# First norms in a two-block float32 kernel: high and low parts written by ScalarE and VectorE, squares summed one unit later

## What was changed

ScalarE writes the high parts of the scaled x straight into `a0`, and VectorE writes the low parts with one operation of its own for each tile. The squares of the first four pairs of tiles are made and added by GpSimd, those of the last four are made by ScalarE during the weight splits of unit 1 and added by GpSimd. The matmul that sums them stands after the second chunk of unit 1 instead of after unit 0. In the first stage x comes in four transfers, each ahead of one weight chunk, and the constants, last in the queue, are waited for only ahead of the summing matmul. The second stage has the same change without the transfers. The diff, without the declarations of the new semaphores and field, the lines in `act` that pass `emit` and the squares to `act_split`, and the line that takes `emit` out of `pool_finish`:

```diff
@@ -155,13 +156,13 @@
 
 KINDS = {
     "rwkv": Kind(1, 1), "z": Kind(0, 0, 1), "conv": Kind(3, 1, 1), "acc": Kind(),
-    "resid": Kind(0, 0, 1, 1, 1), "emit": Kind(0, 0, 1, 1, 1), "sumsq": Kind(0, 0, 1, 1),
+    "resid": Kind(0, 0, 1, 1, 1), "emit": Kind(), "sumsq": Kind(0, 0, 1, 1),
     "relu2": Kind(0, 1, 1, 1), "gate": Kind(2, 1, 1), "val": Kind(0, 1, 1, 1),
     "scaled": Kind(), "plain": Kind(), "tok": Kind(), "bias": Kind(0, 1), "sigmoid": Kind(0, 0, 1),
     "glu_gate": Kind(0, 0, 1), "glu_val": Kind(0, 0, 1, 1), "br_attn": Kind(),
     "br_ssm": Kind(0, 1, 1, 1),
 }
-SPLITS = ("resid", "emit", "relu2", "val", "glu_val", "br_ssm")
+SPLITS = ("resid", "relu2", "val", "glu_val", "br_ssm")
 
 
 def at_least(eng, s, value):
@@ -256,7 +262,9 @@
         t = self.total
         ph.base = dict(t)
         ph.k = k
-        if kind != "emit":
+        if kind == "emit":
+            t["emits"] += 1
+        else:
             t["c"] += units * nc_
             t["u"] += units
         for f, a_unit in k.counts().items():
@@ -319,12 +328,15 @@
             last = ph
         self.act_finish(eng, last, last.units - 1, (last.base["u"] + last.units - 1) % 2)
 
-    def act_split(self, eng, ph, v, j, emit=None):
+    def act_split(self, eng, ph, v, j, emit=None, squares=None):
         c0 = ph.base["c"]
         for k in range(ph.nc):
+            if squares and k < 2:
+                for pv in (4 + 2 * k, 5 + 2 * k):
+                    self.emit_square(eng, squares, pv)
             if emit:
                 for pv in (2 * k, 2 * k + 1):
-                    self.act_finish(eng, emit, pv, pv % 2)
+                    self.emit_high(eng, emit, pv)
             n = j * ph.nc + k
             slot = (c0 + n) % RING
 
@@ -332,6 +344,53 @@
 
             at_least(eng, self.s_used, (v - j) * ph.nc + (c0 + n - RING + 1))
             eng.activation(self.hi[:, slot, :], self.raw[:, slot, :], ACT.Copy).then_inc(self.s_hi, 1)
+
+    def emitted(self, ph):
+        return ph.after is not None and ph.after.kind == "emit"
+
+    def emit_high(self, eng, ph, pv):
+        if ph.src:
+            ph.src(eng, pv)
+        for i in (2 * pv, 2 * pv + 1):
+            ins = eng.activation(ph.out[:, i, 0, :], tile(self.x, i), ACT.Copy, scale=self.par(ph.g, i))
+        ins.then_inc(self.s_ehigh, 1)
+
+    def emit_square(self, eng, ph, pv):
+        eng.activation(self.square_slot(pv), pair(self.x, pv), ACT.Square).then_inc(self.s_esq, 1)
+
+    def square_slot(self, pv):
+        return (self.th[:, 0], self.th[:, 1], self.ta[:], self.tq[:])[pv % 4]
+
+    def emit_low(self, eng, ph, pv):
+        eng.wait_ge(self.s_ehigh, ph.base["emits"] * KT // 2 + pv + 1)
+        for i in (2 * pv, 2 * pv + 1):
+            ins = eng.scalar_tensor_tensor(out=ph.out[:, i, 1, :], in0=tile(self.x, i), scalar=self.par(ph.g, i),
+                                           in1=ph.out[:, i, 0, :].bitcast(F32), op0=ALU.mult, op1=ALU.subtract)
+        ins.then_inc(self.s_elow, 1)
+
+    def emit_sum(self, eng, ph, spare):
+        e = ph.base["emits"]
+        links = [e * 10]
+
+        def link(ins):
+            links[0] += 1
+            ins.then_inc(self.s_elink, 1)
+            eng.wait_ge(self.s_elink, links[0])
+        at_least(eng, self.s_sum, ph.base["norm"])
+        for pv in range(4):
+            if ph.src:
+                ph.src(eng, pv)
+            xp = pair(self.x, pv)
+            link(eng.tensor_tensor(spare[:] if pv else self.sq[:], xp, xp, ALU.mult))
+            if pv:
+                link(eng.tensor_tensor(self.sq[:], self.sq[:], spare[:], ALU.add))
+        for pv in range(4, 8):
+            eng.wait_ge(self.s_esq, e * 4 + pv - 3)
+            ins = eng.tensor_tensor(self.sq[:], self.sq[:], self.square_slot(pv), ALU.add)
+            if pv < 7:
+                link(ins)
+        ins.then_inc(self.s_esum, 1)
+        eng.wait_ge(self.s_esum, e + 1)
 
     def act_finish(self, eng, ph, v, s):
         k, b, kind = ph.k, ph.base, ph.kind
@@ -339,10 +398,10 @@
             return
         if k.evac:
             eng.wait_ge(self.s_evac, v + (b["evac"] + 1))
-        elif kind != "emit":
+        else:
             eng.wait_ge(self.s_free, v + (b["u"] + 1))
         done = self.s_fin
-        if kind in ("resid", "emit", "sumsq"):
+        if kind in ("resid", "sumsq"):
             at_least(eng, self.s_pool, v + b["pool"])
             if kind == "sumsq":
                 eng.activation(self.tq[:], pair(self.x, v), ACT.Square).then_inc(done, 1)
@@ -368,12 +427,15 @@
             ins.then_inc(done, 1)
 
 
-    def dve(self, eng, phs, aside=None, at=None):
+    def dve(self, eng, phs, aside=None, at=None, emit=None):
         at = at or phs[-1]
         last = None
         for ph in phs:
             def step(v, j, ph=ph, last=last):
                 for k in range(ph.nc):
+                    if emit and ph is phs[0] and isinstance(v, int) and v == 0:
+                        self.emit_low(eng, emit, 2 * k)
+                        self.emit_low(eng, emit, 2 * k + 1)
                     self.split_low(eng, ph, v, j, k)
                 if isinstance(v, int) and v == 1 and aside and ph is at:
                     aside(eng)
@@ -530,7 +592,7 @@
                 if isinstance(v, int) and v == 0 and aside and ph is phs[-1]:
                     aside(eng)
                 self.unit(eng, ph, v, j)
-                if isinstance(v, int) and v == 0 and ph.sum_after:
+                if isinstance(v, int) and v == 0 and ph.sum_after and not self.emitted(ph):
                     self.sum_squares(eng, ph)
             self.loop(eng, ph, step)
 
@@ -543,7 +605,10 @@
             slot = (b["c"] + n) % RING
             eng.wait_ge(self.s_lo, (v - j) * ph.nc + (b["c"] + n + 1))
             if isinstance(v, int) and v == 0 and ph.after:
-                eng.wait_ge(self.s_pool, ph.after.base["pool"] + 2 * (k + 1))
+                if self.emitted(ph):
+                    eng.wait_ge(self.s_elow, ph.after.base["emits"] * KT // 2 + 2 * (k + 1))
+                else:
+                    eng.wait_ge(self.s_pool, ph.after.base["pool"] + 2 * (k + 1))
             for t in range(2):
                 out = self.acc[:, s, t * T:(t + 1) * T]
                 for q in range(CK):
@@ -563,10 +628,17 @@
                         eng.matmul(out, self.hi[:, slot, cols], a[:, 1, :], start=False, stop=False)
                         ins = eng.matmul(out, self.lo[:, slot, cols], a[:, 0, :], start=False, stop=closes)
             ins.then_inc(self.s_used, 1)
+            if isinstance(v, int) and v == 1 and k == 1 and ph.sum_after and self.emitted(ph):
+                self.sum_squares(eng, ph)
 
     def sum_squares(self, eng, ph):
 
-        eng.wait_ge(self.s_pool, ph.base["pool"])
+        if self.emitted(ph):
+            if ph.x_ready:
+                ph.x_ready(eng)
+            eng.wait_ge(self.s_esum, ph.after.base["emits"] + 1)
+        else:
+            eng.wait_ge(self.s_pool, ph.base["pool"])
         at_least(eng, self.s_root, ph.norm - 1)
         for t in range(2):
             ins = eng.matmul(self.work[:, 3, 0:T], self.const("ones"), self.sq[:, t, :],
@@ -2097,6 +2169,7 @@
             ua = alloc(nc, uas, "ua", [P, GA2, T])
             with ExitStack() as rg:
                 s.ring(rg, "_2")
+                spare = alloc(nc, rg, "spare_2", [P, 2, T])
                 clear_pads(nc, s)
                 emit = s.phase("emit", "", KT // 2, 0, 2, None, "emit", out=s.a0, g="norm2_g")
                 pa = s.phase("in_a", "w_in_2", GA2 // 2, 4, 2, s.a0, "bias", out=ua, g="b_in", after=emit,
@@ -2114,12 +2187,11 @@
 
                     @block.vector
                     def _(eng):
-                        s.dve(eng, [pa])
+                        s.dve(eng, [pa], emit=emit)
 
                     @block.gpsimd
                     def _(eng):
-                        for v in range(KT // 2):
-                            s.pool_finish(eng, emit, v, v % 2)
+                        s.emit_sum(eng, emit, spare)
 
                     @block.tensor
                     def _(eng):
@@ -2162,10 +2234,11 @@
 def build(nc, dram, out_dram):
     with ExitStack() as whole:
         s = Stream(nc, whole, dram)
-        s_load = whole.enter_context(nc.semaphore("inputs_loaded"))
+        s_load = [whole.enter_context(nc.semaphore(f"inputs_loaded{i}")) for i in range(4)]
+        s_const = whole.enter_context(nc.semaphore("constants_loaded"))
         s_prm = whole.enter_context(nc.semaphore("parameters_loaded"))
         s_zero = whole.enter_context(nc.semaphore("pads_zeroed"))
-        mixers(nc, dram, s, s_load, s_prm, s_zero)
+        mixers(nc, dram, s, s_load, s_prm, s_const, s_zero)
         states = nc.dram_tensor("state_tables", (4, P, S5_COLS), F32, kind="Internal").ap()
         attention_and_mlp(nc, dram, s, states)
         second_block(nc, dram, s, out_dram, states)
@@ -2190,9 +2263,14 @@
         lw = semaphores(nc, st)("low_rank_loaded")
```

(42 more changed lines are left out.)

## What the kernel has to compute

```python
def rms_norm(x, g, eps=1e-6):                  # both norms of the change have this form
    return x * rsqrt(mean(x * x, axis=-1) + eps) * g

# first block (x: 1 x 256 x 2048, float32)
h = rms_norm(x, norm_mix_g)
u = h @ w_in                                   # 2048 x 6096: inputs of both mixers
...                                            # RWKV-7 and SSD mixers, out projection,
...                                            # memory cross-attention, relu^2 MLP
x = rms_norm(x, final_norm_g)                  # end of the first block
# second block
h = rms_norm(x, attn_norm_g_2)
proj = h @ w_in_2 + b_in_2
...                                            # window attention, S5 scan, gates, conv MLP
return rms_norm(x, final_norm_g_2)
```

## Baseline

| | |
|---|---|
| Time, median of 3 (lowest to highest) | 3169.97 us (3169.21 to 3174.21) |
| Profiled execution | 3171.66 us, span 3169.9 us |
| TensorE busy | 2875.9 us, 91% |
| VectorE busy | 1818.0 us, 57% |
| ScalarE busy | 1261.3 us, 40% |
| GpSimd busy | 542.7 us, 17% |
| Mean granted clock of TensorE | 0.952 |
| HBM traffic | 161 GB/s over the span |

### One profiled run, no edit

One profiled execution on the slowest core, in us unless ns is written; L12 is line 12 of the kernel. 1 busy time (PEld: TensorE's weight loads), 2 busy tenths in 40 slices (PEclk: granted clock), 3 DMA queues, 4 the chain that ended last, 5 costly groups with the idle time before them and its releaser, 6 DMA issues. The chain is left out here.

```text
span 3169.9 us, 60880 instructions
## 1 busy us (share of the span) xinstructions
PE 2875.9 (91%) x24170; PEld 2815.5 (89%) x24170; DVE 1818.0 (57%) x2051; ACT 1261.3 (40%) x1508; POOL 542.7 (17%) x608
## 2 busy tenths in 40 slices
PE   5999687789998999999999867799788999999998
PEld 5999486589997999999999866699788999999997
DVE  3656844555443565555555444587464755665665
ACT  4343311353333544444444343443444443444443
POOL 2000121237001217500461120000021010000001
PEclk8999788899999999999999978899899999999999
DMA  4554000354652556675667331464454666566564
GB/s 168 193 192 146 14 1 1 133 167 152 212 187 77 191 187 198 194 233 191 197 194 232 128 135 52 180 220 134 166 169 144 205 193 196 186 201 194 186 200 140
DMA packets 137830, 513.95 MB, mean 162 GB/s; under 512 B 15297, under 2 KB 15553, under 8 KB 136257
## 3 DMA queue, kind: packets, MB, share of 16 engines
q1 hardware_dynamic: 137664, 511.65, 49.2%
HBM read 503.19 MB, written 8.40 MB: 161 GB/s over the span
## 5 line engine op out<-in xcount | busy, mean ns | idle before, releaser
L562 PE MATMUL acc<-a,hi 128*128 128x256 f32 x2336 | 649.9, 278 | 49.9 <-POOL a L523 36.7
L563 PE MATMUL acc<-a,hi 128*128 128x256 f32 x2336 | 648.6, 278 | 0.0
L564 PE MATMUL acc<-a,lo 128*128 128x256 f32 x2336 | 648.4, 278 | 0.0
L562 PE MATMUL acc<-a,hi_f 128*128 128x256 f32 x2304 | 637.5, 277 | 11.5 <-DVE lo_f L396 10.9
L563 PE MATMUL acc<-a,hi_f 128*128 128x256 f32 x2304 | 637.1, 276 | 0.0
L564 PE MATMUL acc<-a,lo_f 128*128 128x256 f32 x2304 | 637.0, 276 | 0.0
L396 DVE TENSOR_TENSOR lo_f<-raw_f,hi_f 128x1024 fp32r<-128x1024 f32 x288 | 384.0, 1346 | 333.4 <-ACT hi_f L334 333.0
L396 DVE TENSOR_TENSOR lo<-raw,hi 128x1024 fp32r<-128x1024 f32 x292 | 363.4, 1264 | 320.9 <-ACT hi L334 320.5
L562 PEld LDWEIGHTS acc<-a,hi 128*128 128x128 f32 x2336 | 442.7, 190 | 51.3 <-issue 51.2
L562 PEld LDWEIGHTS acc<-a,hi_f 128*128 128x128 f32 x2304 | 433.7, 188 | 12.1 <-issue 12.1
L563 PEld LDWEIGHTS acc<-a,hi 128*128 128x128 f32 x2336 | 442.7, 190 | 0.1
(11 more groups left out here) (499 smaller groups left out, 5671.1 us busy)
## 6 DMA issues: line engine op xcount, KB each, us to landing
raw_f<-in_ffn SPq DMA_DIRECT2D x256, 512.0 KB, 4.3
raw_in<-in_w_in SPq DMA_DIRECT2D x96, 512.0 KB, 4.0
raw<-in_up_gate SPq DMA_DIRECT2D x88, 512.0 KB, 4.3
raw<-in_up_val SPq DMA_DIRECT2D x88, 512.0 KB, 4.3
raw<-in_down SPq DMA_DIRECT2D x88, 512.0 KB, 4.2
raw_g<-in_w_in SPq DMA_DIRECT2D x64, 512.0 KB, 3.5
raw_x<-in_w_out SPq DMA_DIRECT2D x32, 512.0 KB, 4.3
raw_x<-in_wq SPq DMA_DIRECT2D x32, 512.0 KB, 4.2
```

Source lines behind the costliest of these rows:

```text
L562: eng.matmul(out, self.hi[:, slot, cols], a[:, 0, :], start=opens, stop=False)
L563: eng.matmul(out, self.hi[:, slot, cols], a[:, 1, :], start=False, stop=False)
L564: ins = eng.matmul(out, self.lo[:, slot, cols], a[:, 0, :], start=False, stop=closes)
```

## Forecast, written ahead of the run

Where the change acts, GpSimd and not TensorE was taken as the limit. Net gains of 30 us in the first stage and 24 in the second total about 54: 3170 - 54 = 3116 us, range 3108 to 3127.

## Timing with the edit

The kernel now needs 1.4% less time.

| | before | after |
|---|---|---|
| Time, median (lowest to highest) | 3170.95 us (3169.21 to 3174.21, 4 runs) | 3128.84 us (3126.28 to 3130.11, 4 runs) |
| Ratio | | 0.9863, 95% interval 0.985 to 0.9875 |
| Span of the profiled execution | 3169.9 us | 3128.3 us |
| TensorE busy | 2875.9 us | 2867.0 us |
| VectorE busy | 1818.0 us | 1843.9 us |

The forecast was 3116 us with a range of 3108 to 3127. The time fell as forecast in direction, by 42.1 us, and ended above the range.

A forecast was written before the change was run, and what follows sets the result against it.

The forecast's parts named there:

- handed each pair of tiles back and forth in series: Unit 0, both norm stages: the change breaks GpSimd's ping-pong with ScalarE; TensorE waited 4.75 us for GpSimd's low part.
- the price of VectorE's low parts: Unit 0 after the change: each chunk needs four VectorE operations like the 0.40 us ones, besides a 1.28 us split.
- so TensorE shouldn't starve: Unit 0: later chunks need 2.7 us on ScalarE and 3.1 on VectorE, behind a first chunk of 5.1 us.
- 10.4: First stage: TensorE can start near 10.4 us, after x's first quarter, table load, high parts and splits.
- 30 and 24 were forecast: Net gains of the two norm stages: 30 us in the first and 24 us in the second.
- the collision: Both stages: GpSimd's eleven square operations, stretched by VectorE to 2.25 us, come late; 3172 us; slower by over 0.2%: chance 0.01.
- The second stage's three gaps: Second norm stage: three gaps of 4.9 us, with three chunks made warm (3 x 2.4), are 22 us.
- The 36.7 us of waiting: Second norm stage: TensorE waits 36.7 us for GpSimd's low-part line, in the same loop as the first.
- VectorE's 3.1 us a chunk: Unit 0: four operations like the 0.40 us ones and a 1.28 us split take VectorE 3.1 us a chunk.
- The root and the first read-out: Start of unit 2: root, reciprocal and first evacuation sit close to it and give back about 2 us.
- x's first quarter: First stage: a quarter of x should land near 5.0 us, where all of x had landed at 8.97.
- One cold chunk and then warm ones: Unit 0: a chunk costs 5.1 us cold, 2.7 warm; one cold and three warm end the first near 23.7 us.

## Afterwards

### Why the prediction was right about the gain and wrong about its size

**The main cause of the 42 us.** In unit 0, the first 256 output columns of the projection behind each of the two norms, TensorE stood still because ScalarE and GpSimd handed each pair of tiles back and forth in series: 10.1 us a chunk, against 5.1 of matmuls. That was predicted, and it held. The kernel before, given only a second buffer for the squares so that the two engines overlap, took 3138.1 us instead of 3169.1, 31 of the 42 us. In it TensorE still waited 4.7 us for GpSimd's low parts in the first unit 0 and 5.9 in the second. The other 11 us came with the low parts on VectorE, the later sum and the earlier x together; with x's transfers put back the changed kernel took 3130.2 us, so they are little of it, and the other two were not separated.

**The step that failed: the price of VectorE's low parts.** The prediction priced each of them by a 0.40 us operation, and a chunk of VectorE's work (four of them and a weight split) at 3.1 us, "so TensorE shouldn't starve". That price came from a stretch in which GpSimd was idle (the end of the first block). In the changed kernel GpSimd squares and adds beside them, and four took 5.21 us at the start of the first stage and 4.25 at the start of the second; only one of the eight groups of four, which met an idle GpSimd, took 1.66. TensorE therefore started at 15.25 us, not 10.4, and then waited 1.08 us in the first stage and 1.19 and 1.77 us in the second, the last of these followed by a stretch at a clock of 0.68. With GpSimd's squares and sums left out (one copy in their place, so the sum is incomplete), four low parts took 1.67 us, TensorE started at 10.30, and the kernel took 3115.25 us, 13.6 us less than with them. Its two stages gained 30.5 and 24.0 us, where 30 and 24 were forecast, so this one term is enough to explain the miss. The prediction did have the collision, as its way to a slower kernel, but counted it as GpSimd being stretched by VectorE and coming late with the sum. It went the other way round: the sum was ready at 25.3 us, more than 10 us before its matmul at 35.90, and VectorE, which was on the path, paid.

**Smaller terms that were off.** That the two gains agree within half a microsecond is in part luck, since other terms missed by 1 to 2 us and partly cancelled. The second stage's three gaps were put at 4.9 us each; in the trace of the kernel before they are 5.48, 5.38 and 5.36, 1.5 us more in all. The 36.7 us of waiting that the prediction gave for this loop were not all in it: 20.45 of them lie ahead of the loop's first matmul. VectorE's 3.1 us a chunk are 2.9 by their own terms (four times 0.40, and 1.28), and without GpSimd beside it a chunk took 2.7. The root and the first read-out at the start of unit 2 were charged with about 2 us; TensorE waited 0.40 us there.

The Trainium skill, SBUF — State Buffer, section "Who interferes with whom", says that "A DVE instruction with two SBUF inputs contends with a GpSimd instruction that reads SBUF". It calls the ports that the two share an exclusive lock and has the order of issue decide which of them blocks. This case's traces agree with the first: the low parts read x and the high part, and beside GpSimd operations of 1.10 to 1.33 us each of the first four took 1.26 to 1.49 us, against 0.48 with GpSimd's operations left out. Either engine can be the one that grows: in the kernel with the squares held back it was GpSimd, from 1.04 and 1.27 to 1.90 and 2.15 us. That the order of issue decides was not tested.

**Whether it can be had by order alone.** With the whole computation kept and GpSimd held back until the low parts were done, TensorE started at 10.54 us but then waited 7.0 and 6.9 us for the sum in the two stages, worked at a clock of 0.50 after the first of these waits, and the kernel took 3131.5 us. The 13.6 us are the price of eleven GpSimd operations in each stage that run next to a busy VectorE; holding them back moved the price and did not remove it.

**The early start.** The prediction had x's first quarter at 5.0 us, and it came at 5.43. Of its own this part is small: with x in one transfer and the constants waited for at the start, TensorE began at 20.47 us and the first stage's summing matmul came 5.1 us later, but the whole kernel took 3130.2 us, and the 1.4 us between it and 3128.8 lie within the intervals. Why the difference shrank on the way is open.

**The clock.** One cold chunk and then warm ones were forecast, and that held in the first stage (22 matmuls from 15 to 20 us, 41 in the next 5). In the second stage it held for three chunks only: after the wait of 1.77 us ahead of the fourth, TensorE ran 26 matmuls in 5 us at a clock of 0.68.

### What to carry to other kernels

Price a moved operation from rows in which the engines beside it do what they will do after the move: here four operations that take 1.67 us alone took 5.21 us with GpSimd's squares and additions running next to them. Look for a serial hand-over first; one more buffer gave three quarters of what the redistribution gave. When two engines hold each other up, see which is on the path at that time; here holding GpSimd back made it the path in its turn, by 7.0 us.

### What the runs showed of the hardware that I had not expected

- Where both engines issued one operation after the other, the one with the short operations lost most. VectorE's five operations between 7.77 and 15.19 us (four low parts and a weight split, 7.4 us) are 2.9 us of work alone (1.67 and 1.22), while GpSimd's four operations that began beside the low parts took only 0.06 us more each (1.10 and 1.33 against 1.04 and 1.27).
- TensorE's clock fell to the lower level, 0.50, after a wait of 7.0 us and the four summing matmuls took 2.04 us instead of 1.02. It also fell for a part of a stretch (0.68 over 5 us) after waits of only 1.19 and 1.77 us that ended 4.8 us apart, but not after a single wait of 3.00 us in the same stage of another kernel.
